# A two-block model kernel: small DRAM round trips issued by another engine, another buffer for one weight half, and a new order of weight splits and token copies

### Which function is being tuned?

```python
def second_block(x, c, w_ada, b_ada, g_pre, g_post, w_in, ...):
    for l in range(DEPTH_2):
        mod = c_act @ w_ada[l] + b_ada[l]
        shift, scale, gate = ...
        h = rms_norm_2(x, g_pre[l]) * (1.0 + scale) + shift
        (cq, ckv, kr, za, qb_, kb_, vb_, zb, qc, kc, vc, zc, gcols) = split_cols(h @ w_in[l], IN_SPLITS)
        o_a = (mla_branch(...) * jax.nn.silu(za)) @ w_o_mla[l]
        o_b = (swa_branch(...) * jax.nn.silu(zb)) @ w_o_swa[l]
        o_c = (diff_branch(...) * jax.nn.silu(zc)) @ w_o_diff[l]
        g = jax.nn.sigmoid(gcols).reshape(B, S, N_BRANCH, D)
        y = (g[:, :, 0] * o_a + g[:, :, 1] * o_b + g[:, :, 2] * o_c) @ w_out[l]
        x = x + gate * rms_norm_2(y, g_post[l])
    return x
```

### What does the change do?

Four things move. The twelve small transfers of the delta rule's blocks and inverses that GpSimd's queue issued are issued by SyncE, in front of the weight blocks that had to wait for them. The second half of `w_o_diff_2` is cast into the buffer `p` and no longer into `w0` or `w1`; as `p` shares memory with the attention probabilities, its cast waits until the layer's last use of them. Between the two layers, the last two pieces of the second weight section are split behind the second tile's residual update, not ahead of it. At the head of the first layer GpSimd's casts wait for the first tile's normed tokens, and ScalarE copies that tile ahead of one square of the second tile.

```diff
+            elif name == "w_o_diff_2" and i == 1:
+                home = "p"
...
-                    eng.wait_ge(un_V.sem, 8 * (3 * plan[n][1] + (3 if home == "q0" else 0)))
+                    eng.wait_ge(un_V.sem, 8 * (3 * plan[n][1] + (3 if home == "q0" or plan[n][0] == "w_o_diff_2" else 0)))
...
                 _, _, _, nk, _, w = plan[n]
+                if n == FIRST_ROWS_HALF:
+                    sp.wait_ge(lt_dve.sem, lt_dve.at("LT", GH - 1))
+                    for q in range(QN):
+                        both = bass.AP(tensor=blocks.tensor, offset=q * 32 * SQ * SQ, ap=[[SQ, SQ], [SQ * SQ, 2 * GH * TT], [1, SQ]])
+                        sp.dma_start(both, LT[q * SQ:(q + 1) * SQ].rearrange("p h i n -> p (h i) n")[:, :, q * SQ:(q + 1) * SQ]
+                                     ).then_inc(squares_out, 16)
+                    sp.wait_ge(squares_out, BLOCKS_OUT)
+                    for d, dst in ((0, Uin), (1, Uraw)):
+                        one = bass.AP(tensor=blocks.tensor, offset=d * SQ * SQ, ap=[[2 * SQ * SQ, 64], [1, SQ * SQ]])
+                        sp.dma_start(dst[64 * d:64 * d + 64, :], one).then_inc(blocks_in, 16)
+                    sp.wait_ge(blocks_in, 32)
+                if n == NEXT_ROWS_HALF:
+                    sp.wait_ge(inv_dve.sem, inv_dve.at("V"))
+                    for d in range(2):
+                        one = bass.AP(tensor=inverses.tensor, offset=d * SQ * SQ, ap=[[2 * SQ * SQ, 64], [1, SQ * SQ]])
+                        sp.dma_start(one, V[64 * d:64 * d + 64, :]).then_inc(squares_out, 16)
+                    sp.wait_ge(squares_out, INV_OUT)
+                    sp.wait_ge(nat_out.sem, 8)
+                    for q in range(QN):
+                        sp.dma_start(Yc[q * SQ:(q + 1) * SQ, :, :, 0, :].rearrange("p h c n -> p (h c) n"), block_rows(inverses, 0, q)
+                                     ).then_inc(inv_in, 16)
+                    sp.wait_ge(inv_in, 16 * QN)
+                    sp.wait_ge(inv_back, 16 * QN)
                 for m in last_users(n):
                     sp.wait_ge(*block_free(m))
-                if n == FIRST_ROWS_HALF:
-                    sp.wait_ge(blocks_in, 32)
-                if n == NEXT_ROWS_HALF:
-                    sp.wait_ge(inv_in, 16 * QN)
-                    sp.wait_ge(inv_back, 16 * QN)
...
             combine_root(0)
+            ln_copies(0, 0)
             combine_square("x", 1, 1).then_inc(cmb_act.sem, cmb_act.one("mean1"))
-            ln_copies(0, 0)
...
                     if l < L2 - 1:
-                        if t == 0:
-                            split_lo(read)
+                        split_lo(read if t == 0 else read + 3)
                         normed_tokens(l + 1, t)
                         if t == 0:
                             split_lo(read + 1)
                         split_tokens(l + 1, t)
                         if t == 0:
-                            split_lo(read + 3)
+                            split_lo(read + 2)
...
-            pool.wait_ge(lt_dve.sem, lt_dve.at("LT", GH - 1))
-            for q in range(QN):
...
-            for d, dst in ((0, Uin), (1, Uraw)):
...
-            pool.wait_ge(inv_dve.sem, inv_dve.at("V"))
...
             pool.wait_ge(squares_out, INV_OUT)
             pool.wait_ge(nat_out.sem, 8)
-            for q in range(QN):
-                pool.dma_start(Yc[q * SQ:(q + 1) * SQ, :, :, 0, :].rearrange("p h c n -> p (h c) n"), block_rows(inverses, 0, q)
-                               ).then_inc(inv_in, 16)
...
             pool.wait_ge(sw_pe.sem, 2)
+            pool.wait_ge(ln_dve.sem, ln_dve.at("xn0", 0))
             for q in range(2 * len(parts_of)):
```

More of the change, by code:

```diff
@@ L3150, in link @@
                 pool.wait_ge(pool_chain, n_chain[0])
-            pool.wait_ge(lt_dve.sem, lt_dve.at("LT", GH - 1))
-            for q in range(QN):
[L3154 to L3157, removed]
-            for d, dst in ((0, Uin), (1, Uraw)):
-                one = bass.AP(tensor=blocks.tensor, offset=d * SQ * SQ, ap=[[2 * SQ * SQ, 64], [1, SQ * SQ]])
-                pool.dma_start(dst[64 * d:64 * d + 64, :], one).then_inc(blocks_in, 16)
-            pool.wait_ge(inv_dve.sem, inv_dve.at("V"))
-            for d in range(2):
-                one = bass.AP(tensor=inverses.tensor, offset=d * SQ * SQ, ap=[[2 * SQ * SQ, 64], [1, SQ * SQ]])
-                pool.dma_start(one, V[64 * d:64 * d + 64, :]).then_inc(squares_out, 16)
             pool.wait_ge(squares_out, INV_OUT)
             pool.wait_ge(nat_out.sem, 8)
-            for q in range(QN):
-                pool.dma_start(Yc[q * SQ:(q + 1) * SQ, :, :, 0, :].rearrange("p h c n -> p (h c) n"), block_rows(inverses, 0, q)
-                               ).then_inc(inv_in, 16)
             pool.wait_ge(inv_dve.sem, inv_dve.at("XY"))
```

### What does the profiler show before the change?

The page is one execution under the profiler, slowest core; times in us unless marked ns, Lnnn a source line. Parts: engine busy times, 40 slices in busy tenths (PEclk is TensorE's granted clock), DMA queues, the critical chain, the costliest instruction groups (busy, mean ns, idle before and its releaser), DMA issues.

```text
span 1220.0 us, 16035 instructions
## 1 busy us (share of the span) xinstructions
PE 1080.2 (89%) x6379; PEld 795.1 (65%) x6379; DVE 666.4 (55%) x1175; ACT 428.2 (35%) x1013; POOL 210.4 (17%) x197
## 2 busy tenths in 40 slices
PE   7999999989896865567799999999899999999987
PEld 5999754557674311132277987886677798788666
DVE  4986966435944100010453556768784346666875
ACT  5767442237543100000455213115245521321432
POOL 0000011411201000000020222233530123223250
PEclk9999999999998978788899999999999999999999
DMA  8542347898079999999964253452332426345210
GB/s 273 175 154 93 138 125 221 285 376 313 28 309 345 420 421 421 421 421 421 356 165 172 76 205 138 139 194 90 139 140 89 172 70 211 139 138 175 102 70 35
DMA packets 96540, 255.58 MB, mean 209 GB/s; under 512 B 10193, under 2 KB 16642, under 8 KB 84690
## 3 DMA queue, kind: packets, MB, share of 16 engines
q1 hardware_dynamic: 92604, 250.82, 55.8%
q0 software_dynamic: 1152, 3.06, 1.1%
q10 hardware_dynamic: 2710, 0.68, 0.3%
HBM read 251.70 MB, written 2.59 MB: 208 GB/s over the span
## 4 chain that ended last, share of the span: by engine, by line
PE 57%; DMA 17%; DVE 16%; ACT 6%; issue 2%; SPq 1%; POOL 1%; ACTq 0%; DVEq 0%; POOLq 0%
PE bank L860 54%; DMA ring<-in_w_gate_dram 6%; DVE ring_r L2390 3%; PE bank L869 3%; DVE acc L2514 3%; DMA ring<-in_w_ada_dram 2%; DMA ring<-in_w_down_dram 2%; DMA ring<-in_w_up_dram 2%; DMA bias<-in_w_up_dram 2%; ACT ring L1811 1%; DVE ring L2527 1%; ACT L1811 1%; SPq L782 1%; ACT xT L1811 1%; ACT oa L1811 1%
## 5 line engine op out<-in xcount | busy, mean ns | idle before, releaser
L3238 POOL CAST w_hi_r<-ring 128x1024 fp32r<-128x1024 f32 x130 | 142.9, 1127 | 627.4 <-DMA ring<-in_w_in_dram 258.8
L2390 DVE TENSOR_TENSOR ring_r<-ring,w_hi_r 128x1024 fp32r<-128x1024 f32 x136 | 184.9, 1389 | 51.9 <-POOL w_hi_r L3238 51.9
L860 PE MATMUL bank<-ring_r,xT_hi 128*128 128x512 f32 (+2 forms) x448 | 172.1, 384 | 0.0
L860 PE MATMUL bank<-w_hi_r,xT_hi 128*128 128x512 f32 (+1 forms) x368 | 147.8, 402 | 6.0 <-DVE xT_r L2395 2.8
L860 PE MATMUL bank<-w_hi_r,xT_r 128*128 128x512 f32 (+1 forms) x368 | 141.7, 385 | 0.0
L2514 DVE SCALAR_TENSOR_TENSOR acc<-raw,cols,acc 128x256 f32<-128x256 f32 x216 | 86.8, 486 | 16.6 <-ACT acc L1811 16.6
L860 PE MATMUL bank<-ring,xsT 128*32 128x512 f32 x320 | 76.7, 784 | 21.4 <-DMA bias<-in_w_up_dram 6.5
L860 PEld LDWEIGHTS bank<-ring_r,xT_hi 128*128 128x128 f32 x448 | 85.0, 190 | 14.4
L860 PEld LDWEIGHTS bank<-w_hi_r,xT_hi 128*128 128x128 f32 x368 | 69.4, 189 | 31.4 <-issue 9.3
L860 PE MATMUL bank<-xT,ring 128*128 128x256 f32 x384 | 85.5, 383 | 0.0
L860 PEld LDWEIGHTS bank<-xT,ring 128*128 128x128 f32 x384 | 73.4, 192 | 10.6 <-issue 0.6
(11 more groups left out here) (425 smaller groups left out, 2163.6 us busy)
## 6 DMA issues: line engine op xcount, KB each, us to landing
ring<-in_w_in_dram SPq DMA_DIRECT2D x34, 2048.0 KB, 8.0
ring<-in_w_ada_dram SPq DMA_DIRECT2D x24, 1024.0 KB, 8.0
ring<-in_w_gate_dram SPq DMA_DIRECT2D x24, 1024.0 KB, 21.3
ring<-in_w_out_dram SPq DMA_DIRECT2D x8, 2048.0 KB, 7.9
ring<-in_w_up_dram SPq DMA_DIRECT2D x16, 1024.0 KB, 26.2
ring<-in_w_down_dram SPq DMA_DIRECT2D x16, 1024.0 KB, 25.8
ring<-in_w_in_dram SPq DMA_DIRECT2D x12, 1024.0 KB, 8.9
bias<-in_w_up_dram SPq DMA_DIRECT2D x6, 1024.0 KB, 25.3
```

The costliest lines, as they stand in the source:

```text
L860: return release(nc.tensor.matmul(o, lhsT, rhs, start=start, stop=stop))
L2390: tt(lo, raw_, hi.bitcast(F32), ALU.subtract).then_inc(lo_done.sem, lo_done.one("piece"))
L3238: nc.gpsimd.tensor_copy(hi, raw_).then_inc(hi_done.sem, hi_done.one("piece"))
```

### How fast was the old version?

| | before |
|---|---|
| median of 3 runs | 1219.17 us (1218.22 to 1222.28) |
| the profiled execution, its own time | 1221.83 us |
| span of the profile | 1220.0 us |
| TensorE matmuls busy | 1080.2 us (89%) |
| VectorE busy | 666.4 us (55%) |
| ScalarE busy | 428.2 us (35%) |
| GpSimd busy | 210.4 us (17%) |
| the chain that ended last | PE 57%, DMA 17%, DVE 16%, ACT 6%, issue 2%, SPq 1%, POOL 1% |

### What was predicted before the run?

In four places TensorE or the weight stream waits for a short chain. Terms 3.0 + 1.0 + 4.0 + 1.4 = 9.4 us, less 0.4 us for chains other waits catch, gave 9.0 us: 1210.2 us, range 1205.5 to 1214.5 us.

### What happened to the run time?

Change in run time: -0.57%.

| | before | after |
|---|---|---|
| median | 1219.54 us (5 runs, 1218.22 to 1222.28) | 1213.32 us (5 runs, 1212.19 to 1215.09) |
| ratio, 95% interval | | 0.9943 (0.9928 to 0.9958) |
| span of the profile | 1220.0 us | 1211.5 us |
| GpSimd busy | 210.4 us | 204.8 us |

The kernel got faster by 6.2 us between the medians; the two profiled executions are 8.5 us apart, and 1.1 us of that stands between them before the first changed instruction (VectorE clears its buffer at 163.96 us before, at 162.85 us after).

What follows compares the result with a forecast made beforehand.

Steps and rivals of the forecast that it cites:

- the early cast: At each layer's end: casting the second half of `w_o_diff_2` early into `p` saves 2.0 us per layer, 4.0 us.
- strongest way to the other side: Earlier casts slow VectorE's splits, and a moved transfer holds SyncE's weight stream some 8 us: about 1224 us; slower, chance 0.03.
- shorter waits in the output product: Output product: shorter waits come on top of the earlier low part, within the 2.0 us counted for each layer.
- The two DRAM round trips: Delta rule: SyncE issuing the small transfers takes 1 to 2 us off each trip, 3.0 us in all.
- The new split order: Between the layers: half of a 3.82 us group of splits leaves the second tile's chain, counted at 1.4 us.
- The head of the first layer: First layer's head: two slow one-column VectorE instructions fall back when GpSimd's casts wait, about 1.0 us.

### Why was the prediction right in direction and range, and too high in its gain?

**What was forecast and what came.** 9.0 us were forecast (1210.2 us, range 1205.5 to 1214.5 us); the kernel went from 1219.54 to 1213.32 us, 6.2 us. The main cause of the gain is that TensorE and the weight stream wait less at two places: the first DRAM round trip of the delta rule, where VectorE's idle time fell from 9.12 to 7.06 us, and the second tile's normed tokens between the layers, where TensorE's wait fell from 2.2 to 0.3 us. With the transfers alone the kernel took 1217.42 us, 2.9 us (1.5 to 4.4) less than before, the one part whose gain stands clear of the noise by itself. That the time fell into the range is in part luck. The largest term was empty, and the 4.8 us that the traces locate (below) would have given 1214.7 us, just outside; 1.4 us more, which were not located, brought it in.

**The step that failed: the early cast of the second half of `w_o_diff_2` into the buffer `p`, counted at 4.0 us for the two layers' ends, brought nothing.** The cast did come early. But GpSimd then went on to the next casts at once, and VectorE's four splits (weight less its cast, which TensorE waits for) ran beside them at 2.0 us each where they take 1.2 us alone; before, only two of the four had been slowed. TensorE waited 3.25 us once where it had waited 1.05 and 2.26 us. With the early cast alone the kernel took 1220.27 us, a ratio of 0.9995 (0.9982 to 1.0007) to before; with it taken out of the changed kernel, 1214.24 us. The prediction named this collision, but still counted 2.0 us for each layer, next to a wait of 2.26 us. The earlier casts slowing the splits by about as long as they were late, which it had as its strongest way to the other side, is what happened at the layers' ends. Of the shorter waits in the output product that it counted on, one of 0.69 us went away in the first layer, and none in the second.

**That it was the overlap is shown, not argued.** With one wait added to the changed kernel, which held GpSimd's next casts until those four splits were done, the splits fell to 1.2 us, TensorE's wait to 1.07 us, each layer's end (from the first tile's transposes of the attention output to the second tile's transposes of the gated sum) to 22.3 us, from 25.42 and 23.45 us, and the kernel took 1210.08 us. On the same chip the changed kernel without the early cast took 1214.24 us, so early cast and hold together are worth 4.2 us, the size that was predicted for the early cast alone. How much of it the hold would give without the early cast was not measured. The Trainium skill, "SBUF — State Buffer", section "SBUF: two separate sides", says that a GpSimd instruction that reads SBUF and a VectorE instruction with two SBUF inputs contend for a shared port pair, the one that starts first holding it for the whole instruction and the other blocking; by that rule these splits and casts slow each other. The traces agree: a split of 1.2 us and a cast of 1.0 us, each alone, take 2.05 and 2.03 us side by side, nearly their sum.

**The two DRAM round trips, counted at 3.0 us, gave 1.9 us.** Their small transfers went from GpSimd's queue to SyncE's. VectorE's first idle time was 8.96 to 9.12 us in the four traces with GpSimd's transfers and 7.06 to 7.25 us in the four with SyncE's, 1.9 us less on average, near the top of the 1 to 2 us forecast for each trip. The second gave nothing (9.65 to 9.78 us, and 9.63 to 9.74 us): ScalarE issues half of the loads, and its queue came to them only at 206.68 us, behind its copies out of PSUM, with its last load issued at about 208.2 us. The faster half had nothing to decide. That ScalarE shared the trip stood in the trace of before, where its loads started at 208.97 us, 0.26 us ahead of GpSimd's. VectorE waited for the later of the two, and ScalarE's copies ahead of its loads wait for TensorE, which the first trip had not moved: the last such wait ended 1.1 us earlier than before (204.84 and 205.97 us), and that much the two executions had been apart ahead of the change.

**The new split order (two of four splits between the layers moved behind the second tile's residual update), counted at 1.4 us, gave 1.9 us at full clock and 2.5 us on average in the traces.** The mechanism was as forecast: at full clock the gain is about half of the 3.82 us that the four splits took. The clock, which the forecast did not count, comes on top. From the first tile's residual update to the second tile's first product all four kernels with the new order took 22.23 or 22.24 us. The four with the old one took 24.11, 24.14, 25.43 and 25.44 us (24.78 us on average). The larger values hold twelve products at 0.56 of full clock behind the 2.2 us wait. No kernel with the new order had that dip. In time alone this part measured 0.6 us, with an interval from 2.3 us faster to 1.1 us slower, so the traces carry this number and the timing allows it.

**The head of the first layer, where GpSimd's casts now wait for the first tile's normed tokens, was counted at 1.0 us and gave about 0.5 us.** The two one-column instructions of VectorE fell from 0.84 and 0.95 us to 0.16 us each. Those 0.84 us were of one execution: in the three other traces without this part only one of the two was slow (1.01 us). But the first split then waited 0.61 us for its later cast and took 2.02 us beside the next. The stretch from the last residual sum of the first tile to the second tile's tokens went from 20.83 to 21.31 us in the four traces without this part to 20.47 to 20.48 us in the four with it.

**The sum.** The early cast took 0.8 us at the layers' ends (24.67 us on average in four with it, 24.29 us in ten without it, two layers), because the clock fell there more often, and gave 0.6 us in the first layer's output product: a loss of 0.1 us, not told from nothing. With 1.9 for the trips, 0.5 for the head and 2.5 for the order, the traces show 4.8 us. The medians are 6.2 us apart, and the interval of the ratio allows 5.1 to 8.8 us. So 1.4 us, and by the interval at least 0.3 us, is not located. It was not settled: between the end of the second trip and the last experts' sums, where the weight stream rules, single executions of all eight kernels took 379.7 to 386.9 us, which hides it.

### What carries over to other kernels?

An operand made ready earlier is only as good as what the engine that made it does next. If that engine goes on to work that slows the consumer, the wait moves and does not end, so look at what fills the freed time and, if need be, hold it back with a wait. Before a transfer is moved to a faster queue, find every queue whose loads the consumer waits for, and what stands ahead of them. Parts of a change below 0.3% are read from stretches between two fixed instructions in several traces, as their effect on the whole time drowns.

### What did the runs show of the hardware that had not been expected?

- TensorE's granted clock fell behind some waits and not behind others of the same length. Behind the 3.25 us wait in the changed kernel, twelve products took 5.2 us at 0.50 of full clock in one layer and 2.9 us at 1.00 in the other. It fell behind a 2.26 us wait too (with the early cast taken out of the changed kernel, 0.56 from 867.15 us on in the first layer, and 1.00 from 1171.7 us on in the second). In ten layer ends without the early cast four were 1.37 us longer for this; behind the 3.25 us wait three of four had the dip. It fell once behind a 1.67 us wait (0.50 from 878.6 us on, with the casts held back). A shorter wait thus saved more than itself on average between the layers: behind the wait of about 2.2 us two of four traces had the dip, and all four with the 0.3 us wait ran at full clock. The Trainium skill, "TensorE: Matmul & The Clock Gate", section "What's actually happening", says that the throttled state is the default and activity releases it, which agrees with a clock that falls behind waits.
- The slowdown of VectorE beside GpSimd reaches small instructions as well: one with a single column took 0.95 us beside a cast and 0.16 us without.
- It goes both ways: where splits on VectorE and casts on GpSimd of 128x1024 ran side by side for their whole length, each took 2.0 us, against 1.2 and 1.0 us alone.
